# A row pitch of 4608 bytes instead of 4096 for the later weights in DRAM

**Trace summary.** The page is one execution under the profiler, slowest core; times in us unless marked ns, Lnnn a source line. Parts: engine busy times, 40 slices in busy tenths (PEclk is TensorE's granted clock), DMA queues, the critical chain, the costliest instruction groups (busy, mean ns, idle before and its releaser), DMA issues.

```text
span 827.2 us, 12113 instructions; the slowest of 8 cores (822.5 to 827.2 us)
## 1 busy us (share of the span) xinstructions
PE 791.2 (96%) x4709; PEld 595.0 (72%) x4709; DVE 476.0 (58%) x995; ACT 345.7 (42%) x681; POOL 48.3 (6%) x120
## 2 busy tenths in 40 slices
PE   7999999999999999999989999999999999989965
PEld 6887677677777778888987667999999487323311
DVE  4978999999888775477885993422210233111001
ACT  5466988978788844433135544210011010101100
POOL 2000000300021021000011100000000000000000
PEclk8999999999999999999999999999999999999999
DMA  8341344344434322322999525999999999999995
GB/s 242 101 131 52 102 114 116 109 109 116 102 102 116 88 81 98 101 89 69 316 330 314 198 61 175 347 323 333 331 315 318 294 316 343 320 344 327 328 330 183
DMA packets 49480, 169.21 MB, mean 205 GB/s; under 512 B 5648, under 2 KB 6928, under 8 KB 49424
## 3 DMA queue, kind: packets, MB, share of 16 engines
q1 hardware_dynamic: 46032, 158.81, 59.5%
q0 software_dynamic: 2240, 7.34, 4.4%
q10 hardware_dynamic: 1152, 2.29, 0.9%
HBM read 168.10 MB, written 0.33 MB: 204 GB/s over the span
## 4 chain that ended last, share of the span: by engine, by line
PE 81%; DVE 7%; DMA 6%; ACT 4%; issue 2%; SPq 0%; DVEq 0%
PE pb L1040 14%; PE pb L873 13%; PE pb L874 12%; PE pb L875 12%; PE pb L1048 10%; DMA wb<-in_ffn_out 5%; PE pb L1239 5%; PE pb L984 4%; PE pb L1186 2%; PE pb L1256 2%; PE pb L1138 1%; DMA H<-in_x 1%; DVE CV L1866 1%; PE pb L1173 1%; PE pb L1121 1%
## 5 line engine op out<-in xcount | busy, mean ns | idle before, releaser
L873 PE MATMUL pb<-XR,wr 128*128 128x512 f32 x344 | 141.6, 412 | 0.0
L874 PE MATMUL pb<-XL,wr 128*128 128x512 f32 x344 | 135.2, 393 | 0.0
L875 PE MATMUL pb<-XR,wl 128*128 128x512 f32 x344 | 135.0, 392 | 0.0
L1373 ACT ACTIVATE wr<-raw 128x1024 fp32r<-128x1024 f32 (+1 forms) x60 | 62.4, 1039 | 59.5 <-PE pb L875 56.7
L1694 DVE TENSOR_TENSOR wl<-raw,wr 128x1024 fp32r<-128x1024 f32 (+1 forms) x60 | 72.1, 1202 | 25.6 <-ACT wr L1373 25.4
L1040 PE MATMUL pb<-XW,wb 128*128 128x130 f32 (+1 forms) x720 | 83.1, 275 | 0.2 <-DVE after_xr L2095 0.2
L1040 PEld LDWEIGHTS pb<-XW,wb 128*128 128x128 f32 x720 | 81.9, 191 | 0.5 <-DVE after_xr L2095 0.4
L873 PEld LDWEIGHTS pb<-XR,wr 128*128 128x128 f32 x344 | 65.1, 189 | 16.3 <-issue 3.6
L875 PEld LDWEIGHTS pb<-XR,wl 128*128 128x128 f32 x344 | 65.1, 189 | 14.4
L874 PEld LDWEIGHTS pb<-XL,wr 128*128 128x128 f32 x344 | 65.3, 190 | 12.8 <-issue 0.2
L1866 DVE SCALAR_TENSOR_TENSOR CV<-U,vec,CV 128x512 f32<-128x512 f32 x72 | 54.1, 752 | 2.6
(11 more groups left out here) (438 smaller groups left out, 1274.8 us busy)
## 6 DMA issues: line engine op xcount, KB each, us to landing
raw<-in_ssm_in SPq DMA_DIRECT2D x40, 512.0 KB, 3.9
wb<-in_ffn_in SPq DMA_DIRECT2D x22, 512.0 KB, 13.4
wb<-in_ffn_out SPq DMA_DIRECT2D x21, 512.0 KB, 17.5
DB<-cum POOLq DMA_DIRECT2D x28, 256.0 KB, 4.6
wb<-in_ffn_a SPq DMA_DIRECT2D x14, 512.0 KB, 18.2
wb<-in_mix_rows SPq DMA_DIRECT2D x12, 512.0 KB, 6.5
wb<-in_mix_cx SPq DMA_DIRECT2D x12, 512.0 KB, 5.7
wb<-in_mla_in SPq DMA_DIRECT2D x11, 512.0 KB, 11.0
```

Source lines behind the costliest of these rows:

```text
L873: e.matmul(o, r, xr, start=first, stop=False)
L874: e.matmul(o, r, xl, start=False, stop=False)
L875: return e.matmul(o, l, xr, start=False, stop=last)
L1373: e.activation(wr[j % NS][:, 0:width(j)], raw[j % NR][:, 0:width(j)], ACT.Copy).then_inc(s_hi, 1)
```

**Starting point.**

- median of 3 runs: 828.12 us (827.78 to 829.87)
- profiled execution: 828.98 us, span of the slowest core 827.2 us
- spans of the 8 cores: 822.5 to 827.2 us
- TensorE busy: 791.2 us (96%)
- DMA, the whole span: 169.21 MB, mean 205 GB/s
- DMA, 540 to 580 us and 740 to 780 us: engines' share 1.00, 328 and 327 GB/s
- `ffn1_out` (pitch 11264 B): issued 531.9 to 573.4 us, median 17.5 us from issue to landing
- `ffn2_out` (pitch 4096 B): issued 769.9 to 801.9 us

**Reference program.**

```python
def swiglu(h, w_in, w_out):
    gate, up = jnp.split(h @ w_in, 2, axis=-1)
    return (jax.nn.silu(gate) * up) @ w_out

def reference(x, ...):            # x (1, 512, 1024) float32
    x = first_block(x, ...)       # a Mamba-2 layer, then a layer of latent attention
    # second_block:
    x = x + 0.5 * swiglu(rmsnorm(x, ffn1_norm), ffn1_w_in, ffn1_w_out)   # 1024 -> 2 x 2816 -> 1024
    x = x + hybrid_mixer(rmsnorm(x, mix_norm), w_in, ...)                # w_in 1024 x 7168, three 1024 x 1024
    x = x + 0.5 * swiglu(rmsnorm(x, ffn2_norm), ffn2_w_in, ffn2_w_out)
    return rmsnorm(x, final_norm)
```

**Patch.** On the host, eight of the later weight tensors get 128 unused float32 behind each row of 1024. In the program the same 1024 columns of each row are read, with the same instructions into the same buffers. `ffn1_out`, `ffn2_b`, the attention's weights and the first layer's keep their layout. The padded tensors have 44 + 40 + 16 + 8 + 8 + 8 + 32 + 22 = 178 units of 512 KB.

```diff
@@ lay_out
     f["ffn2_out"] = z["ffn2_w_out_2"][0].reshape(22, 128, 1024)[F2_ORDER]
+    for n in PADDED:
+        f[n] = np.pad(f[n], ((0, 0), (0, 0), (0, 128)))
@@ program
     dr["ffn1_out"] = Units(dr["ffn1_out"])
+    for n in PADDED:
+        dr[n] = Padded(dr[n])
     build(nc, dr, out)
+
+PADDED = ("ffn1_in", "mix_rows", "mix_cx", "proj_a", "proj_b", "mix_out", "ffn2_a", "ffn2_out")
+
+
+class Padded:
+    def __init__(self, ap):
+        self.ap = ap
+
+    def __getitem__(self, n):
+        return self.ap[n][:, 0:1024]
```

**Estimate beforehand.** The prediction took the transfer rate to bound the end, with TensorE close behind. Its sum was 828.1 + 0 us, with 2.7 us either way per 1% of rate; leaning faster, it gave 827.0 us, range 817 to 832.

**After the run.** About level: a run takes 0.26% more time than it did.

The kernel became slightly slower: 830.87 us against 828.34 us (medians of 13 runs each), ratio 1.0026, 95% interval 1.0018 to 1.0034, some 2.2 us. The ratio leaves out the one slow execution of each kernel (847.46 and 848.20 us). The program of the change differs in nothing but the addresses that it reads from; both profiles count 49480 DMA packets and 169.21 MB. The profile after is taken on core 5, the one before on core 7. The profiled execution of the change is the fastest of its thirteen (829.40 us), so its trace shows the loss rather too small.

A forecast was written before the change was run, and what follows sets the result against it.

The forecast's parts named there:

- What bounds the kernel: From about 545 to 815 us the DMA engines are always busy at some 330 GB/s; TensorE clearly waits only near the end.
- The kernel before holds a test: ffn1_out, rows 11264 bytes apart, averages 330 GB/s; ffn2_out, rows 4096 apart, 331; so the power-of-two pitch shows no cost.
- the term of the pitch: Moving 178 units from pitch 4096 to 4608 matters only if pitch sets DRAM's answering speed; put at 0 us.
- Rows off a 4096-byte boundary cost nothing: In weight reads, starting rows off a 4096-byte boundary shows no cost, judged from ffn1_out's rate.
- One per cent of the rate over 270 us is 2.7 us: From about 545 to 815 us, a 1% difference in transfer rate, either way, means 2.7 us, 0.3% of the run.
- The rival: Engines meet in the same DRAM parts; 3% higher rate takes off 8 us, to 820; faster by over 0.3%: chance 0.34.
- The lean: Whole run slightly faster, 827 instead of 828.1 us, since every core reads in the same order and all would be relieved.
- the likeliest case: Run time within 0.3% of the kernel before, chance 0.47; slower by over 0.3% had 0.19.

**Why the prediction was wrong.**

**The cause.** A weight unit of 512 KB is read by 16 DMA engines, each of which carries a share of it, and TensorE may use the unit only when the last share has landed. With rows 4608 bytes apart in DRAM the engines move less at first, and they get out of step. Between 665 and 705 us, when the projections' weights land, the mean rate of the 8 cores fell from 333.0 to 325.9 GB/s. These bytes were nearly made up again (331.4 against 327.4 GB/s between 705 and 765 us), the lag of the slowest engine was not: the last input unit of the second feed-forward part landed, as the mean over its 16 shares, 116.9 us after the first issue for the projections in both kernels, but its last share came at 118.8 us before the change and at 120.3 us after. TensorE was not delayed until about 780 us, as the queue had a lead; from then on it goes by the last shares. It stood idle on that part's last input units for 0.8 us where it had not waited for them before, and the end came 2.2 us later (ratio 1.0026, 1.0018 to 1.0034; the traced execution, the fastest of the change, shows somewhat less). That the layout of the late units does it is shown by runs: with the same padding placed behind each unit, rows contiguous, the ratio was 0.9999; with the 78 units read from 665 us on alone at pitch 4608 it was 1.0025, and with those at pitch 8192 1.0078. The part of the lag is read from the traces of these kernels, and no run changed it by itself: at that same unit the last share was 1.5 to 1.9 us behind the mean in the kernel before and in those with contiguous rows, 3.4 us with the change, 4.5 us with the 78 late units alone at pitch 4608 and 5.9 us with them at pitch 8192.

Point by point:

- *What bounds the kernel: transfers at the end, TensorE close behind.* Right, but drawn too narrowly. The prediction looked for the price where TensorE visibly waits for the last weights. Pitch 8192 on the 24 units that land before that, under matmuls without a pause, cost 0.76%, and on the 22 last units 0.32%.
- *The kernel before holds a test: `ffn1_out`, rows 11264 bytes apart, lands at 330 GB/s, `ffn2_out`, contiguous, at 331, so the pitch costs nothing.* This is the step that failed: one pitch stood in for another, and the term of the pitch was put at nothing. In a program that only reads, a block of pitch 11264 took 47.2 us and a contiguous one 47.0 to 47.1, but one of pitch 4608 took 47.4 to 48.4. And the test looked at the rate alone, where most of the loss came from how far the last engine was behind. The figures could not have shown 2% either: each was the mean of three windows of one core that ranged from 307 to 343 GB/s, and over 8 cores the contiguous `proj_a` and `proj_b` landed at 340.6 GB/s (685 to 695 us) and `ffn1_out` at 329.4 (545 to 590 us), so that tensors that land at different times differ by more than the effect. (The 17.5 us by which the prediction dates the landing of `ffn1_out` is a median over both tensors; on core 7 its units landed from 548 to 582 us.)
- *Rows off a 4096-byte boundary cost nothing.* Right: contiguous rows starting 2048 bytes later gave 0.9999 (0.9990 to 1.0008).
- *One per cent of the rate over 270 us is 2.7 us.* The wrong measure. The engines are not busy all this time: at 655 to 665 us the queue runs low (284 GB/s), and padding the units read before cost nothing that could be measured (1.0002). After 665 us the rate is first lower and then higher: 7.1 GB/s over 40 us are 0.28 MB, 0.9 us at 330 GB/s, and 0.24 MB of them were made up by 765 us. By the mean over the shares the last unit but one landed 149.8 us after the first issue for the projections before and 149.9 us after; the last share came at 152.1 and 153.2 us. It was the lag that lasted.
- *The rival: a power-of-two pitch makes the engines meet in the same parts of DRAM, relief gives 820 us.* No run was faster than the kernel before beyond its interval. The pitch of 4096, with contiguous rows, was not a burden; the larger power of two, 8192, was the slowest.
- *827.0 us, leaning to faster.* The lean had no row behind it; the one reason given, relief on every core at once, is the rival that did not come. The range of 817 to 832 held the time, and the change by less than 0.3% was named as the likeliest case, but its direction was the other one.

The chip's DRAM, more than the engines, looks like the limit, though no run shows it: 16 engines with work all the time moved only 324 GB/s over the span in the run that did nothing but read, and the rate changed with the layout alone. The Trainium skill, page "HBM Reference", section "Specifications (TRN2)", says that two cores share one stack and gives each about 358 GB/s when both stream. The traces agree as far as they go: with all 8 cores reading, the mean over the cores stayed at or below 346 GB/s in every window of 10 us that was compared between 508 and 805 us.

**Open.** Why a pitch of 4608 or 8192 bytes puts the engines out of step was not shown, nor why one of 11264 moves bytes as fast as contiguous rows do; that pitch was not tried on the late units. The lag also answers, as far as traces can, why pitch 8192 on three groups of the late units (ratios 1.0076, 1.0063 and 1.0032 one at a time) cost more in sum than on all of them (1.0078). It stays once it is there: with the first 24 of the late units alone at pitch 8192 the last share was 5.8 us behind the mean at the 17th unit of the tensor that follows them, though that tensor was contiguous, and with all 78 at that pitch 5.3 us. So most of what the later units could have added was there already.

**What to carry to other kernels.**

Of the layouts tried here on the late units only the contiguous ones cost the kernel nothing; if padding is wanted, put it between the blocks that a transfer reads, where 64 KB behind every 512 KB cost nothing. When a queue paces a kernel, look at the last of a transfer's landings and not only at the rate: the rate of this kernel had recovered when the delay came. A stretch in which TensorE never waits may still be the one that decides, when the queue builds its lead there: ask from which point on the queue is never empty again. Before the time of an issue is taken for the progress of the engine that frees its buffer, ask whether the buffer had long been free. To read a 2% effect from a trace, average a window over all cores, and don't compare two tensors that land at different times on one core.

**What was not expected of the hardware.**

Contiguous reads are not evenly fast. With all engines busy, means over the 8 cores, GB/s:

| us | before | padding behind units | late units contiguous, 2048 bytes on | the change | late units alone at pitch 4608 |
|---|---|---|---|---|---|
| 685 to 695 | 340.6 | 341.8 | 340.5 | 333.2 | 335.4 |
| 695 to 705 | 343.5 | 340.9 | 344.1 | 335.1 | 337.5 |
| 705 to 715 | 307.5 | 301.4 | 304.8 | 328.1 | 326.8 |
| 735 to 745 | 344.6 | 345.4 | 342.2 | 334.5 | 337.4 |
| 755 to 765 | 308.1 | 310.0 | 311.9 | 330.8 | 327.2 |

In these rows the contiguous layouts run at 340 to 345 and fall to 301 to 312 twice, at the same times in the three kernels with contiguous units; the padded ones hold 327 to 338 without the dips. Over 705 to 765 us the padded layout is even a little faster (331.4 against 327.4 GB/s before), and yet its units are ready later, by their last shares. And the unchanged `ffn1_out` shows the same trade: at 545 to 560 us it has 314.2 GB/s before and 335.1 after, at 560 to 575 us 335.5 and 325.8, so that a tensor's rate hangs also on how the tensor ahead of it was laid out. What makes the dips is not known; that they fade in the kernels whose engines are out of step fits a dip that all engines meet together, but no run tests it.
